# Panel-by-panel last products and an outer-product second layer norm, with the first norm's vectors spread by matmuls

### What is the reference?

```python
def layer_norm(x, g, b):
    mu = x.mean(-1, keepdims=True)
    var = jnp.square(x - mu).mean(-1, keepdims=True)
    return (x - mu) * lax.rsqrt(var + LN_EPS) * g + b

x = layer_norm(ALPHA * x + merged @ w_o, ln1_g, ln1_b)      # after attention
for e in range(16):                                          # top-2 routing of 16 experts
    he = silu(xt @ w1[e]) * (xt @ w3[e])                     # 2048 -> 1024
    moe = moe + combine[:, e:e + 1] * (he @ w2[e])           # 1024 -> 2048
ple = sigmoid(x @ w_ple_gate) * (p @ w_ple)
out = layer_norm(ALPHA * x + moe + ple, ln2_g, ln2_b)
```

### What does the change do?

Four things. (1) The last pair's w2 is loaded and multiplied one panel of 512 columns at a time, two steps to a panel. (2) g of the second norm is spread into PSUM by a matmul with a matrix of ones and multiplied into each panel as it is finished; the mean, the shift and b are then added by a matmul of two small factors (an outer product), and tile 1's scaling goes to ScalarE, tile 0's stays on VectorE. (3) The second norm's vectors come as six one-row DMAs, issued ahead of the last pair's loads. (4) g and b of the first norm come as four small DMAs into 16 rows and are spread into PSUM by eight matmuls between steps of the first pair; `x1_half` becomes `x1_panel`, once per panel.

```diff
-LAST_W2 = [(0, 2 * PANEL, 2 * c, 2) for c in range(4)] + [(PANEL * j, PANEL, 4 * c, 4) for j in (2, 3) for c in range(2)]
+LAST_W2 = [(PANEL * j, PANEL, 4 * c, 4) for j in range(NP_) for c in range(2)]
...
+        LN1_BANKS = ((1, 3), (4, 5), (6, 7), (1, 3))
...
-            def ln1_half(h):
-                c = slice(h * (D // 2), (h + 1) * (D // 2))
-                sp.dma_start(g1h, ln1_g[:, c].partition_broadcast(P).rearrange("p a d -> p (a d)")).then_inc(gb_in, 16)
-                sp.dma_start(b1h, ln1_b[:, c].partition_broadcast(P).rearrange("p a d -> p (a d)")).then_inc(gb_in, 16)
-
-            sp.wait_ge(z_used, NP_)
-            ln1_half(0)
+            sp.wait_ge(ln1_zero, 1)
+            for r in (0, 32):
+                sp.dma_start(ln1_raw[r:r + 4, :], ln1_g[0].rearrange("(c x) -> c x", c=4)).then_inc(gb_in, 16)
+                sp.dma_start(ln1_raw[r + 4:r + 8, :], ln1_b[0].rearrange("(c x) -> c x", c=4)).then_inc(gb_in, 16)
...
             load_item(9)
-            sp.wait_ge(x1_ready, 1)
-            ln1_half(1)
...
+            sp.wait_ge(rows_zero, 1)
+            for r in range(3):
+                sp.dma_start(ln2_raw[32 * r:32 * r + 1, :], ln2_g).then_inc(ln2_in, 16)
+                sp.dma_start(ln2_raw[32 * r + 1:32 * r + 2, :], ln2_b).then_inc(ln2_in, 16)
...
-            sp.wait_ge(units_used, U_MOE + GATED * GATE_UNITS)
-            sp.dma_start(g2, ln2_g.partition_broadcast(P).rearrange("p a d -> p (a d)")).then_inc(ln2_in, 16)
-            sp.dma_start(b2, ln2_b.partition_broadcast(P).rearrange("p a d -> p (a d)")).then_inc(ln2_in, 16)
-            for i, (t, h) in enumerate(PIECES2):
-                sp.wait_ge(out_dve, i + 1)
+            for t, h in PIECES2:
+                sp.wait_ge((out_dve, out_act)[t], 2 * h + 2)
...
+                    act.wait_ge(gb_in, 64)
+                    act.copy(ln1_rows, ln1_raw).then_inc(ln1_hi, 1)
...
-                    for n, (c0, width) in enumerate(((0, 2 * PANEL), (2 * PANEL, PANEL), (3 * PANEL, PANEL))):
-                        act.wait_ge(weights_used, it(STEPS, UPS + 4 + 2 * n))
-                        b = B_Y4 + c0 // PANEL
-                        act.copy(Y[:, c0:c0 + width], wide(PS[:, b:b + width // PANEL, :])).then_inc(y_last, 1)
+                    for j in range(NP_):
+                        act.wait_ge(weights_used, it(STEPS, UPS + 2 * j + 2))
+                        act.copy(Y[:, PANEL * j:PANEL * (j + 1)], PS[:, B_Y4 + j, :]).then_inc(y_last, 1)
...
+            act.wait_ge(cols_ps, 1)
+            act.copy(ln2_turned, PS[0:LN2_ROWS, 0, 0:SEQ]).then_inc(turned_ready, 1)
+            for j in range(NP_):
+                act.wait_ge(shift_ps, 2 * j + 1)
+                act.activation(acc[:, 1, PANEL * j:PANEL * (j + 1)], PS[:, B_Y4 + j, :], ACT.Identity,
+                               scale=ln2_rstd[:, 1:2]).then_inc(out_act, 1)
...
+                def gain(j):
+
+                    pe.wait_ge(rows_lo, 1)
+                    if j >= 2:
+                        pe.wait_ge(acc_written, it(8, 2 * (j - 2) + 2))
+                    pe.matmul(PS[:, (j + 2) % 4, :], every_row, ln2_rows[:, PANEL * j:PANEL * (j + 1)], start=True, stop=True).then_inc(g_ps, 1)
+
+                def gained_sum(j):
+
+                    pe.wait_ge(gained, 2 * j + 2)
+                    pe.matmul(PS[:, B_Y4 + j, :], ident[:, :], acc[:, 1, PANEL * j:PANEL * (j + 1)], start=True, stop=False,
+                              skip_group_check=True)
+
+                def shifted(t, j):
+                    pe.matmul(PS[:, B_Y4 + j if t else (j + 2) % 4, :], ln2_turned[:, P * t:P * t + P], ln2_rows[:, PANEL * j:PANEL * (j + 1)],
+                              start=(t == 0), stop=True, skip_group_check=True).then_inc(shift_ps, 1)
+
+                def panel_done(j):
+                    if j == 0:
                         pe.wait_ge(ct_ready, it(1, 1))
-                    pe.wait_ge(y_last, n)
-                    for j in js:
-                        for t in range(TT):
-                            pe.matmul(PS[:, (B_Y4 if t == 0 else 0) + j, :], CT[:, P * t:P * t + P],
-                                      Y[:, PANEL * j:PANEL * (j + 1)], start=True, stop=True).then_inc(sum_ps, 1)
+                    if j >= 2:
+                        pe.wait_ge(gained, 2 * (j - 2) + 2)
+                    pe.wait_ge(y_last, j + 1)
+                    for t in range(TT):
+                        pe.matmul(PS[:, (B_Y4 if t == 0 else 0) + j, :], CT[:, P * t:P * t + P],
+                                  Y[:, PANEL * j:PANEL * (j + 1)], start=True, stop=True).then_inc(sum_ps, 1)
 
                 for s, (c0, width, k0, nk) in enumerate(LAST_W2):
                     if s < len(LAST_W2) - 1:
@@ -1244,11 +1284,31 @@
                     mm.then_inc(weights_used, 1)
                     if s == 1:
                         spread_matrix(it, True)
-                    if s == 4:
-                        panels_done(1, (0, 1))
-                    if s == 6:
-                        panels_done(2, (2,))
-                panels_done(3, (3,))
+                        gain(0)
+                        gain(1)
+                    if s in (2, 4, 6):
+                        panel_done(s // 2 - 1)
+                    if s in (4, 6):
+                        gain(s // 2)
+                        gained_sum(s // 2 - 2)
+                panel_done(NP_ - 1)
+                gained_sum(2)
+                pe.wait_ge(cols_ready, 1)
+                for t in range(TT):
+                    mm = pe.transpose(PS[0:LN2_ROWS, 0, P * t:P * t + P],
+                                      ln2_cols[:, t].rearrange("q b c -> q (b c)")[:, 0:LN2_ROWS].bitcast(F32), ident[:, :])
+                mm.then_inc(cols_ps, 1)
+                pe.wait_ge(turned_ready, 1)
+                for j in range(NP_):
+                    if j == NP_ - 1:
+                        gained_sum(j)
+                    shifted(1, j)
+                    shifted(0, j)
...
+            def ln1_vectors(j, bank_g, bank_b):
+
+                for k, bank in ((j, bank_g), (NP_ + j, bank_b)):
+                    pe.matmul(PS[:, bank, :], ln1_pick[:, k, :], ln1_rows, start=True, stop=True, skip_group_check=True).then_inc(ln1_ps, 1)
...
+                    if first and u == 1:
+                        pe.wait_ge(ln1_lo, 1)
+                        ln1_vectors(0, *LN1_BANKS[0])
+                    if first and u == 3:
+                        ln1_vectors(1, *LN1_BANKS[1])
+                        ln1_vectors(2, *LN1_BANKS[2])
+                    if first and u == 4:
+                        pe.wait_ge(x1_ready, 1)
+                        ln1_vectors(3, *LN1_BANKS[3])
+                    if first and u == 7:
+                        pe.wait_ge(x1_ready, NP_)
                     if first and u in (6, 8):
                         h = (u - 6) // 2
-                        pe.wait_ge(x1_ready, h + 1)
+                        pe.wait_ge(x1_ready, h + 3)
...
-            def x1_half(h):
-
-                a, z_ = [r[:, :, h * (D // 2):(h + 1) * (D // 2)] for r in (acc, Z)]
-                dve.wait_ge(gb_in, 32 * (h + 1))
+            def x1_panel(j):
+
+                c = slice(PANEL * j, PANEL * (j + 1))
+                g, b = LN1_BANKS[j]
+                dve.wait_ge(ln1_ps, 2 * j + 2)
                 for t in range(TT):
-                    for c in (slice(0, PANEL), slice(PANEL, 2 * PANEL)):
-                        last = dve.scalar_tensor_tensor(out=in_order(a[:, t, c]), in0=in_fours(z_[:, t, c]), scalar=ALPHA,
-                                                        in1=in_order(g1h[:, c]), op0=ALU.mult, op1=ALU.mult)
+                    last = dve.scalar_tensor_tensor(out=in_order(acc[:, t, c]), in0=in_fours(Z[:, t, c]), scalar=ALPHA,
+                                                    in1=in_order(PS[:, g, :]), op0=ALU.mult, op1=ALU.mult)
                 link(last)
                 for t in range(TT):
-                    last = dve.scalar_tensor_tensor(out=a[:, t, :], in0=b1h, scalar=ALPHA, in1=a[:, t, :], op0=ALU.mult, op1=ALU.add)
+                    last = dve.scalar_tensor_tensor(out=acc[:, t, c], in0=PS[:, b, :], scalar=ALPHA, in1=acc[:, t, c], op0=ALU.mult, op1=ALU.add)
                 last.then_inc(x1_ready, 1)
...
+                    dve.tensor_tensor(ln1_pick, ident[0:LN1_ROWS, 0:2 * NP_].unsqueeze(2).broadcast_to([LN1_ROWS, 2 * NP_, P]),
+                                      ident[0:LN1_ROWS, 32:32 + 2 * NP_].unsqueeze(2).broadcast_to([LN1_ROWS, 2 * NP_, P]), ALU.add)
+                    dve.wait_ge(ln1_hi, 1)
+                    dve.tensor_tensor(ln1_rows[32:32 + 2 * NP_, :], ln1_raw[32:32 + 2 * NP_, :], ln1_rows[32:32 + 2 * NP_, :].bitcast(F32),
+                                      ALU.subtract).then_inc(ln1_lo, 1)
...
+            def gain(t, j):
+                a = acc[:, t, PANEL * j:PANEL * j + PANEL]
+                dve.wait_ge(g_ps, j + 1)
```

(128 more changed lines are left out.)

### Where does the old version spend its time?

The page is one execution under the profiler, slowest core; times in us unless marked ns, Lnnn a source line. Parts: engine busy times, 40 slices in busy tenths (PEclk is TensorE's granted clock), DMA queues, the critical chain, the costliest instruction groups (busy, mean ns, idle before and its releaser), DMA issues.

```text
span 1641.5 us, 18092 instructions
## 1 busy us (share of the span) xinstructions
PE 1540.4 (94%) x7392; PEld 891.2 (54%) x7392; DVE 597.3 (36%) x1107; ACT 460.9 (28%) x885; POOL 71.6 (4%) x78
## 2 busy tenths in 40 slices
PE   9999999999999999998999999899999889889775
PEld 7888877777688887343453553454444233233221
DVE  5555566666676666313122221221221101111005
ACT  4444455555655443101121121120121010010000
POOL 1100023322100000000000000000000000000000
PEclk9999999999999999999999999999999999999998
DMA  9855654454475745999999999999999999999996
GB/s 340 281 182 179 192 164 136 154 203 144 155 276 181 289 171 231 352 424 424 422 417 422 423 420 416 422 422 419 420 422 425 428 423 426 428 423 426 428 411 258
DMA packets 108830, 540.86 MB, mean 329 GB/s; under 512 B 7688, under 2 KB 10440, under 8 KB 77520
## 3 DMA queue, kind: packets, MB, share of 16 engines
q1 hardware_dynamic: 107168, 533.36, 82.3%
q0 software_dynamic: 1152, 4.24, 0.7%
q10 hardware_dynamic: 432, 2.16, 0.4%
HBM read 537.60 MB, written 2.15 MB: 329 GB/s over the span
## 4 chain that ended last, share of the span: by engine, by line
PE 75%; DMA 22%; DVE 2%; issue 1%; ACT 0%; SPq 0%; POOL 0%; DVEq 0%; ACTq 0%
PE PS L897 37%; DMA ring<-in_w 17%; PE PS L1167 16%; PE PS L1182 11%; PE PS L1144 4%; DMA QKT<-in_w 3%; DMA XH_too<-in_w 1%; PE PS L989 1%; PE PS L1010 1%; PE PS L1000 1%; PE PS L1241 1%; PE PS L934 1%; DMA ring<-in_w_in 0%; PE PS L1229 0%; PE PS L909 0%
## 5 line engine op out<-in xcount | busy, mean ns | idle before, releaser
L897 PE MATMUL PS<-W,XH 128*128 128x512 f32 x1536 | 480.4, 394 | 0.5 <-DVE W L1340 0.5
L1340 DVE TENSOR_TENSOR W<-ring,W 128x512 fp32r<-128x512 f32 x392 | 271.6, 700 | 190.1 <-ACT W L615 186.8
L897 PEld LDWEIGHTS PS<-W,XH 128*128 128x128 f32 x1536 | 283.5, 188 | 76.0 <-issue 16.9
L615 ACT CAST W<-ring 128x512 fp32r<-128x512 f32 x392 | 242.0, 621 | 227.9 <-PE PS L897 223.9
L897 PE MATMUL PS<-W,XL 128*128 128x512 f32 x768 | 299.5, 390 | 0.0
L1167 PE MATMUL PS<-ring,gates 128*64 128x512 f32 x1120 | 257.6, 606 | 35.2 <-DMA ring<-in_w 35.1
L1167 PEld LDWEIGHTS PS<-ring,gates 128*64 128x64 f32 x1120 | 77.6, 139 | 196.9 <-issue 143.8
L1167 PE MATMUL PS<-QKT,gates 128*64 128x512 f32 x704 | 162.0, 606 | 17.6 <-DMA QKT<-in_w 17.4
L897 PEld LDWEIGHTS PS<-W,XL 128*128 128x128 f32 x768 | 144.2, 188 | 30.8
L1182 PE MATMUL PS<-ring,gates 128*64 128x512 f32 x496 | 110.9, 594 | 5.5 <-issue 2.5
L1167 PEld LDWEIGHTS PS<-QKT,gates 128*64 128x64 f32 x704 | 48.5, 138 | 118.5 <-issue 89.4
(11 more groups left out here) (240 smaller groups left out, 996.8 us busy)
## 6 DMA issues: line engine op xcount, KB each, us to landing
ring<-in_w SPq DMA_DIRECT2D x70, 2048.0 KB, 17.9
QKT<-in_w SPq DMA_DIRECT2D x44, 2048.0 KB, 16.9
ring<-in_w SPq DMA_DIRECT2D x70, 1024.0 KB, 14.0
ring<-in_w_in SPq DMA_DIRECT2D x66, 1024.0 KB, 5.2
QKT<-in_w SPq DMA_DIRECT2D x48, 1024.0 KB, 14.2
XH_too<-in_w SPq DMA_DIRECT2D x10, 2048.0 KB, 24.5
ring<-in_w_o SPq DMA_DIRECT2D x16, 1024.0 KB, 5.1
ring<-in_w_pa SPq DMA_DIRECT2D x8, 1024.0 KB, 5.4
```

The lines of the kernel that those rows point to most:

```text
L615: act.copy(WH[:, n % UBUF, :], slot(d)[:, UNIT * q:UNIT * q + UNIT]).then_inc(wh_ready, 1)
L897: mm = pe.matmul(ps[:, t, :], a, b, start=(first and q == 0 and i == 0), stop=(last and q == count - 1 and i == 2), skip_group_check=True)
L1340: dve.tensor_tensor(WL[:, n % UBUF, :], slot(d)[:, UNIT * q:UNIT * q + UNIT], WH[:, n % UBUF, :].bitcast(F32), ALU.subtract).then_inc(wl_r ...
```

### How long did it take before?

| what | value |
|---|---|
| time, median of 3 | 1645.25 us |
| time of the profiled execution | 1643.67 us |
| its span | 1641.5 us |
| TensorE busy | 1540.4 us, 94% |
| VectorE busy | 597.3 us, 36% |
| ScalarE busy | 460.9 us, 28% |
| read from HBM | 537.60 MB |
| chain that ended last | TensorE 75%, DMA 22%, VectorE 2% |

### What happened to the run time?

The edit hardly moved the run time (+0.27%).

The changed kernel takes 1649.45 us (median of 11, 1648.23 to 1650.42), the kernel before in the same runs 1644.63 us (1643.22 to 1646.92). The ratio is 1.0027 with a 95% interval of 1.002 to 1.0035: slower by 4.8 us, between 3.3 and 5.8 us.

What follows compares the result with a forecast made beforehand. Limits: DMA queues full from about 690 us to the weights' end, TensorE freeing buffers before, VectorE's tail after. Sum +2.3 + 1.1 + 1.4 - 2.5 + 0.4 = +2.7 us, near 1648 us; named 1647.8, range 1643.3 to 1651.0 us.

Steps and rivals of the forecast that it cites:

- The opposite case: Queue absorbs the eight matmuls, two extra ones hide in waits, tail gives 5 us: 1641.5 us; faster by over 0.2%: 0.12.
- The removed broadcasts give nothing: First norm's broadcast DMAs lie around holes in the DMA queue before the full stretch; removing their 2 MB gains nothing.
- Eight matmuls at 2.3 us: First norm's new matmuls, in steps that free buffers with TensorE 100% busy, delay the full DMA stretch by 2.3 us.
- Smaller rows in the last w2, 1.1 us: Last pair's first four w2 steps load in 2 KB rows at 387 instead of about 408 GB/s: 1.1 us more.
- Two more matmuls ahead of the last product, 1.4 us: Between the last two steps TensorE does two more matmuls ahead of the last product: 1.4 us more, an estimate.
- The tail 2.5 us sooner: After the last weights, small VectorE operations, matmuls and 512-column passes replace most of eight wide passes: end 2.5 us sooner.
- The stores lose 0.4 us: At the kernel's end the last two stores leave together, which loses 0.4 us again.

### Why was the prediction right, and where its terms missed?

The forecast's sum was 2.7 us more than before the change, from a median of 1645.25 us; it named 1647.8 us with a range of 1643.3 to 1651.0 us. Measured were 4.8 us more, 1649.45 against 1644.63 us. The range held it, but it is wide: it would have held no change at all as well. Of the three outcomes it gave most weight to a change within 0.2%, and what came was the next one, slower by 0.27%. The direction was right, and so were the mechanisms of the loading and of the eight matmuls; the largest error is the size of the tail's gain, where the clock was left out. The opposite case that it named (the eight matmuls and the two extra ones cost nothing, the tail gives 5 us) adds up to 1641.75 us by its own terms, not 1641.5 us, and lies below its own range.

**The main cause.** The largest part of the loss, 2.89 of a net 4.71 us, comes from the eight matmuls that spread the first norm's g and b into PSUM between the first pair's expert steps. Here TensorE has no idle time (it is busy for all of the 60 us from 640 to 700 us, before and after), and a weight buffer is refilled by DMA only when the step that used it is done. So their time delays the refill that opens a stretch of 889 us in which the DMA queue is full, and everything after it moves by as much. From the first step's start to that refill the traces show 42.86 us before and 45.75 us after, +2.89 us. With the vectors brought in by DMA again the stretch was 42.86 us and the kernel took 1646.76 instead of 1649.45 us, 1.9 us over the kernel before. With eight unread matmuls in the same places and nothing else, the kernel before went from 1644.84 to 1647.96 us; with the same eight placed in the last pair, where TensorE waits for weights, it took 1644.56 us.

**The removed broadcasts give nothing: right.** The forecast held that 2 MB less of DMA would bring nothing, because the transfers lay around a hole in the queue. The DMA share from 650 to 660 us went from 0.28 to 0.01, and the full stretch that follows is as long as before, 888.75 against 888.64 us. The stretch ahead of it took 45.79 us with the broadcasts and eight unread matmuls, and 45.75 us in the changed kernel, which has the matmuls without the broadcasts.

**Eight matmuls at 2.3 us: right in kind, too small.** The forecast took their price from four others of the same size. Here the matmuls themselves take 2.44 us, and the steps around the three places where they sit take 0.45 us longer, which the forecast did not have. Together 2.89 us.

**Smaller rows in the last w2, 1.1 us: right.** Loading it one panel at a time halves the rows from 4 to 2 KB. With this alone the rate of the first half fell from about 408 to 387 GB/s and the last product started 1.21 us later. The Trainium skill, "DMA: Bandwidth & Descriptors", section "Why small descriptors are slow (HBM only)", gives a fixed overhead of about 3 cycles per packet beside 32 bytes per cycle. By that, as an estimate, 4 KB rows would be 2% faster than 2 KB rows; the direction agrees with this trace, where the difference is 5%.

**Two more matmuls ahead of the last product, 1.4 us: right, a little large.** They are the one that spreads g of the last panel and a float32 product with the identity. From the start of the combine matmuls of the third panel to the last product it was 1.91 us and is 3.01 us, +1.1 us.

**The tail 2.5 us sooner: the step that missed.** From the start of the last product to the end of VectorE's last pass it was 18.56 us and is 17.14 us, only 1.42 us less. The new norm waits on TensorE at its very end. The forecast counted eight matmuls there, had no term for the clock, and left out a float32 product with the identity that stands among them. TensorE stood idle from 1634.82 to 1637.94 us while VectorE made the small factors. The granted clock was 1.00 up to 1639 us, 0.62 in the microsecond after and 0.50 from 1640 us on, the lower of its two levels (1.2 instead of 2.4 GHz). That float32 product of 128x512 then took 1.91 instead of 1.02 us, and both last passes waited about 1.8 us for TensorE. With twelve unread matmuls in the gap the granted clock stayed at 1.00 until the matmuls were done, and the last pass ended 15.00 us after the start of the last product, 3.56 us sooner than in the kernel before. So the lower clock cost 2.14 us, while the new norm by itself gains 1.06 us more than the forecast's 2.5 us. The two errors partly cancel, and that is luck. The Trainium skill, "TensorE: Matmul & The Clock Gate", section "What's actually happening", says that the clock is set by how busy TensorE has lately been; the traces with and without the twelve matmuls agree (granted clock 1.00 and 0.50 at 1640 us).

**The stores lose 0.4 us: right in kind, too small.** From the last pass to the end it was 3.22 us and is 3.88 us, +0.66 us. Before, half a tile was finished every 2.4 us, the last one 1.2 us after the one before, and all but the last stores ran under the passes that followed. Now the two tiles are finished together, their last passes ending 0.5 us apart: the first store is issued 1640.85 - 1627.58 = 13.27 us after the start of the last product, against 12.61 us before, and all four follow in 4.2 us. In the run with the clock held up by unread matmuls the last pass ended 2.1 us sooner than in the changed kernel, and the end came only 1.0 us sooner, with the queue full of stores at about 405 GB/s.

Together +2.89 (eight matmuls) + 0.11 (the full stretch) + 2.47 (from the last w1/w3 step to the last product) - 1.42 (tail) + 0.66 (stores) = +4.71 us, beside 4.8 us of the medians. Of the 2.0 us that the forecast fell short, 1.1 are the gain of the last pass, 0.3 the stores and 0.6 the eight matmuls; the other terms nearly cancel. The 2.47 us hold the smaller rows (1.21), the two matmuls (1.1) and 0.16 us that no run assigns.

### What carries over to other kernels?

Ahead of a stretch that is bound by a full DMA queue, the engine whose steps free the buffers is the critical one, even if the queue has idle time there. In this kernel 2 MB of DMA in that place cost nothing and eight matmuls cost 2.9 us, while the same eight cost nothing inside the stretch, at steps where TensorE waits 1.2 us for weights. Before trading a broadcast DMA for TensorE work, look at which of the two the stretch around it waits for. A tail that goes back to TensorE after a pause should also be costed at the lower clock; here a pause of 3.1 us led to it, and it cost 2.14 us. A faster tail that finishes everything at once runs into its own stores: half of what the clock gave back was lost to them. Ordering the last passes so that stores can start early may help; no run here tried it.

### What did the runs show of the hardware that was not expected?

- The clock did not fall during the pause but after it: TensorE was idle from 1634.82 to 1637.94 us and the granted clock fell at about 1639.2 us, when it was at work again. It stayed down through 4.7 us of nearly unbroken matmuls.
- Rows of 2 KB moved at 387 GB/s and rows of 4 KB at about 408 GB/s, in loads of the same 2 MB in the same place (1580 to 1596 us: 408 GB/s before, 387 GB/s with the last w2 cut by panels and nothing else). From 1300 to 1500 us, where the weights' rows are 8 KB and more, it was 426 GB/s in the kernel before.
- Groups of two to four 128x128x512 fp32r matmuls put between two steps cost about 0.15 us each on top of the time from their start to the next step's: 2.89 us for eight in three groups, of which 2.44 us are that time. The same placing with unread matmuls gave 2.93 us. Why the steps around a group take longer is not shown.
